# A ring of gathered expert rows with four slots in place of eight

## The chip, the cores and the metric

The kernel runs on one core of a Trainium2 chip. A time is what the device takes for one launch, in microseconds (us). A core has a matrix engine (TensorE, in the profile PE, with its weight loads as PEld), a vector engine (VectorE, DVE), an activation engine (ScalarE, ACT), a general engine that here issues the gathers (GpSimd, POOL), a sequencer that issues plain transfers (SyncE, SP), and 16 DMA engines. They run side by side and wait for each other on semaphores.

## The reference, cut to what matters

The program is one decoder layer for 1024 prompt tokens, 16 meta tokens and 64 sample tokens: an input projection, an S5 scan, a Mamba-2 scan, an output projection, and then a channel mixer with 16384 single-neuron experts. The mixer comes last, and it is where the change lies. For every token eight heads choose 16 experts each, so 128 experts per token. An expert is one row of `u` and one row of `v`, 1024 floats each:

```
def block(args):
    xb, ib, gb = args
    u = u_tab[ib]
    act = jax.nn.gelu(jnp.einsum('thkd,td->thk', u, xb).astype(F32))
    v = v_tab[ib]
    return jnp.einsum('thk,thkd->td', (gb * act).astype(v.dtype), v)
```

The output of the layer is x plus this sum, and a last RMS norm.

## The kernel before, in words

`write_program` runs five stages one after the other. The last is `route_and_experts`; it begins at about 1,880 us of the span and lasts to its end. The tokens lie in nine tiles. The first eight hold 128 tokens each, one per partition. The ninth, the sample tile, has 64 tokens, folded so that each token stands on two partitions.

For a tile the mixer goes through 128 slots (64 in the sample tile). Slot g holds, for every partition, the u row and the v row of this token's g-th expert, side by side: 128 rows of 2048 floats, 1 MiB (1,048,576 bytes). The rows lie in HBM as one table `uv`. One slot takes these steps:

- POOL, line 1576: one indirect DMA gathers the 128 rows into `ring[:, s, :]`. In front of it POOL waits for `group_done` (line 1561), that is, until the matmuls of the slot that had this place before are through.
- DVE, line 1757: when the rows have landed (wait in line 1755), a multiply and sum of the u half with the token's `h_now` gives `dot`. The trace calls it CUSTOM_DVE_ANT_0; the short READ_ACCUMULATOR behind it writes the sum.
- ACT, line 1617: gelu of `dot` gives `act_v`.
- DVE, line 1745 (`weigh`): the identity times `act_v` times the gate gives a diagonal matrix `diag`. It stands one slot late in DVE's order: `weigh(g - 1)` comes behind the dot of slot g.
- PE, line 1832: four matmul records with `diag` as weights add the v half to `acc` and then raise `group_done`.

`GROUP` is 1, so a group is a slot. `place(g)` gives slot g the ring place `g % RING_GROUPS`. The ring, `diag`, `dot`, `act_v` and the landing semaphores `rows_in` have one entry per place.

Between the slots of a tile the routing of the next tile is done, in 64 steps, one behind every second slot (`g % EVERY == EVERY - 1`, with `EVERY` 2): PE makes queries and scores (lines 1803 and 1813), ACT copies them (lines 1604 and 1607), DVE searches for the top 16 (lines 1658 to 1733). On DVE a routing step stands between the dot of an odd slot g and `weigh(g - 1)`. On PE it stands behind the matmuls of the odd slot.

The list of expert numbers is copied into `index_now` in two halves. The half for slots 64 to 127 is copied by POOL in front of gather `RING_GROUPS`, the half for slots 0 to 63 of the next tile in front of gather `GROUPS - RING_GROUPS`.

At the end of a tile PE closes the sum (line 1819), ACT and DVE norm and write it out (lines 1621 to 1623, 1766, 1768), and only then may PE open `acc` for the next tile. DVE copies `gate_now` and `h_now` (lines 1749 and 1750) ahead of the next tile's first dot. POOL doesn't wait for this: it gathers ahead for the next tile as far as the ring has places.

Of the kernel before, what the change touches and what calls it, by code (L numbers as in the profile page):

```python
# [1416 lines left out]
def route_and_experts(nc, D):  # L1417
# [11 lines left out]

    PAIR = 2 * PH  # L1430
    LEAST = -3.0e38
    RING, GROUP = 8, 1
    RING_GROUPS = RING // GROUP
    GROUPS = SLOTS // GROUP
    USES = GROUPS // RING_GROUPS
# [467 lines left out]
def write_program(nc, D):  # L1903

    with ExitStack() as ctx:
        tables = s5_tables(nc, ctx)
        project_tokens(nc, D, tables)
        s5_scan(nc, D, tables)
    mamba_scan(nc, D)
    mix_out(nc, D)  # L1910
    route_and_experts(nc, D)
# [26 lines left out]
```

How the kernel before makes its waits and increments, by code:

```python
    def link(self, ins):  # L73
        self.n += 1
        ins.then_inc(self.sem, 1)
        self.eng.wait_ge(self.sem, self.base + self.n)
# [72 lines left out]
        @block.sync  # L149
# [12 lines left out]
            def store(i, col, width, dst_cols):  # L162
                sp.wait_ge(even_free, i * 4 + 2 + 4)
                sp.wait_ge(odd_free, i * 4 + 2 + 4)
                rows = bass.ds(i * P, P)
                sp.dma_start(D["u"][rows, :], token_out[:, 0:D_MODEL]).then_inc(stored, 16)
                sp.dma_start(D["z"][rows, :], token_out[:, D_MODEL:2 * D_MODEL]).then_inc(stored, 16)
                sp.dma_start(D["dt"][rows, :], token_out[:, 2 * D_MODEL:TOKW]).then_inc(stored, 16)
                sp.dma_start(D["xbc"][:, :, dst_cols], chan_out[:, :, col:col + width]).then_inc(stored, 16)
            with sp.Fori(0, MAIN_TILES) as i:
                sp.wait_ge(x_free, i + 1)
                sp.dma_start(x[:], D["x_all"][bass.ds(i * P + P, P), :]).then_inc(x_in, 16)
                store(i, 0, P, bass.ds(i * P + N_META, P))
            store(MAIN_TILES, 0, SAMPLE, bass.ds(N_META + SEQ, SAMPLE))
            sp.dma_start(D["xbc"][:, :, 0:N_META], chan_out[:, :, SAMPLE:REST]).then_inc(stored, 16)
            sp.wait_ge(stored, 16 * (4 * TILES + 2))
            sp.wait_ge(padded, 16)
# [1 line left out]
        @block.gpsimd  # L181
# [50 lines left out]
            lre, lim = par[:, 0, :], par[:, 1, :]
            pool.wait_ge(lambda_inverted, 1)
            chain.link(nc.gpsimd.tensor_scalar(T(11), a_re, -1.0, None, ALU.add))
```

## Time and profile before

| what | us |
|---|---|
| median of 3 runs | 4732.83 |
| lowest and highest run | 4727.61, 4733.02 |
| span of the profiled execution, first to last instruction | 4728.8 |
| stage of the experts, first gather issued to end of span | 1891.4 to 4728.8 |

The span lies 4.0 us under the median of the runs and inside 1.2 us of the lowest; what lies around the span is a few us. The profiled execution's own time is not among the runs that are listed, so the span stands for it. PE was busy for 3724.3 us of the span, DVE for 2737.7, POOL for 1485.7 and ACT for 691.1. The page cuts the span into 40 slices of 118 us each. The last 24 of them are the stage of the experts.

### The profile page before, as it was taken

To read this page: it belongs to the slowest core of one execution; us is meant where nothing else is said; L and a number is where in the kernel's file an instruction comes from. 1 tells how busy PE (TensorE), PEld (TensorE's weight loads), DVE (VectorE), ACT (ScalarE), POOL (GpSimd) and SP (SyncE) were. 2 spreads that over 40 slices of the span, in tenths; PEclk is the share of its full clock that TensorE was granted. 3 is DMA by queue.
4 is the path that set the end of the run, shared out by engine and by line. 5 is a ranking of instruction groups with operands and counts; after the bars stand their busy time and mean duration, and the time that the engine had idled before them with its cause. 6 is when DMAs were issued, how large, how long until landed. Compare 5 with 4: busy or idle time off the path is not lost.

```text
span 4728.8 us, 44920 instructions
## 1 busy us (share of the span) xinstructions
PE 3724.3 (79%) x12914; PEld 1960.8 (41%) x12914; DVE 2737.7 (58%) x5963; ACT 691.1 (15%) x1844; POOL 1485.7 (31%) x1547
## 2 busy tenths in 40 slices
PE   8999590745469994887977978978878879779777
PEld 5767460723334443432532523534424325325221
DVE  1000529158831114687686785785886876867865
ACT  1110120112223220101101111111111011011110
POOL 3000310401100000444444443454444444444442
PEclk9999755867679997999999999999999999999999
DMA  4111300121131112999999999999999999999998
GB/s 161 61 40 36 75 2 2 47 95 41 34 152 67 54 44 105 411 412 395 413 418 390 415 419 393 412 421 394 416 419 394 416 413 392 415 389 414 420 401 360
DMA packets 253462, 1271.34 MB, mean 269 GB/s; under 512 B 62096, under 2 KB 92432, under 8 KB 113168
## 3 DMA queue, kind: packets, MB, share of 16 engines
q0 software_dynamic: 156672, 1140.92, 58.6%
q1 hardware_dynamic: 96576, 127.93, 8.1%
q8 instruction: 90, 1.47, 0.1%
q14 instruction: 124, 1.02, 0.1%
HBM read 1226.22 MB, written 40.09 MB: 268 GB/s over the span
## 4 chain that ended last, share of the span: by engine, by line
DMA 23%; PE 21%; DVE 8%; issue 7%; POOL 2%; ACT 0%; POOLq 0%; DVEq 0%; SPq 0%; ACTq 0%
DMA pe_ring<-in_uv,pe_index_now 20%; PE pe_acc L1832 15%; PE pe_ps_q L1803 5%; DVE pe_ring L1757 2%; DMA pe_ring<-in_uv,pe_index 2%; POOL pe_ring L1576 2%; DVE pe_work_a L1640 2%; DVE pe_diag L1745 1%; DVE pe_picked L1722 1%; PE pe_ps_s L1813 1%; PE pe_acc L1819 0%; DMA pe_w_q<-in_w_q 0%; DVE pe_top L1699 0%; ACT pe_square L1621 0%; DVE pe_dot L1757 0%
## 5 line engine op out<-in xcount | busy, mean ns | idle before, releaser
L1832 PE MATMUL pe_acc<-pe_ring,pe_diag 128*128 128x512 f32 (+1 forms) x4352 | 2069.4, 618 | 451.7 <-DVE pe_diag L1745 451.1
L1576 POOL DMA_INDIRECT pe_ring<-in_uv,pe_index_now x1024 | 1211.9, 1184 | 1304.8 <-PE pe_acc L1832 1120.5
L1757 DVE CUSTOM_DVE_ANT_0 pe_ring<-pe_ring,pe_h_now 128x1024 f32<-128x1024 f32 x1024 | 1252.7, 1224 | 553.4 <-DMA pe_ring<-in_uv,pe_index_now 550.7
L1832 PEld LDWEIGHTS pe_acc<-pe_ring,pe_diag 128*128 128x128 f32 (+1 forms) x4352 | 786.6, 192 | 1636.7 <-DVE pe_diag L1745 908.2
L1617 ACT ACTIVATE pe_act_v<-pe_dot 128x1 f32<-128x1 f32 x1088 | 220.6, 203 | 2395.1 <-DVE pe_dot L1757 2390.2
L1745 DVE TENSOR_SCALAR pe_diag<-pe_ident,pe_act_v,pe_gate_now 128x128 f32<-128x128 f32 x1024 | 355.3, 347 | 56.3 <-DVE pe_top L1686 7.4
L1803 PEld LDWEIGHTS pe_ps_q<-pe_h_t,pe_w_q 128*128 128x128 f32 x2304 | 280.7, 194 | 63.8 <-issue 61.2
L1803 PE MATMUL pe_ps_q<-pe_h_t,pe_w_q 128*128 128x128 f32 x2304 | 281.5, 277 | 2.2 <-DMA pe_w_q<-in_w_q 2.2
L372 PE MATMUL pj_bank<-pj_w_in,pj_normed_t 128*128 128x512 f32 (+1 forms) x720 | 267.7, 529 | 5.6 <-DMA pj_w_in<-in_w_in 5.6
L1392 PE MATMUL mo_ps_out<-mo_w_out,mo_both_t 128*128 128x512 f32 x576 | 251.2, 594 | 14.7 <-DVE mo_both_t L1342 11.9
L378 PE MATMUL pj_bank<-pj_normed_t,pj_w_in 128*128 128x128 f32 x1728 | 195.2, 276 | 0.0
L378 PEld LDWEIGHTS pj_bank<-pj_normed_t,pj_w_in 128*128 128x128 f32 x1728 | 193.7, 192 | 0.0
L372 PEld LDWEIGHTS pj_bank<-pj_w_in,pj_normed_t 128*128 128x128 f32 x720 | 126.6, 192 | 141.2 <-issue 141.2
L1580 POOL COPY pe_index_now<-pe_index 128x64 int32<-128x64 int32 x1 | 0.2, 236 | 567.2 <-DVE pe_index L1728 567.2
L1392 PEld LDWEIGHTS mo_ps_out<-mo_w_out,mo_both_t 128*128 128x128 f32 x576 | 108.7, 190 | 150.5 <-issue 136.5
L954 PE MATMUL m2p_a<-m2s_x_dt,m2s_decay 128*128 128x64 f32 x288 | 63.5, 422 | 106.7 <-DVE m2s_decay L850 106.7
L440 POOL MEMSET s5s_b_apart<- 128x512 f32 x1 | 0.5, 524 | 426.6 <-POOLq L108 426.6
L1392 PE MATMUL mo_ps_glu<-mo_w_glu,mo_g_t 128*128 128x512 f32 x288 | 127.9, 603 | 1.9 <-ACT mo_g_t L1323 1.9
L314 DVE COPY pj_chan_out<-pj_bank 128x512 f32<-128x512 f32 x18 | 12.5, 692 | 192.0 <-PE pj_bank L378 192.0
L777 PE MATMUL s5p_u_psum<-s5s_ident,s5s_u_rest 128*128 128x128 f32 x64 | 12.5, 278 | 136.3 <-POOL s5s_u_rest L735 136.3
L1757 DVE CUSTOM_DVE_ANT_0 pe_ring<-pe_ring,pe_h 128x1024 f32<-128x1024 f32 x64 | 78.3, 1225 | 61.7 <-DMA pe_ring<-in_uv,pe_index 61.7
L954 PEld LDWEIGHTS m2p_a<-m2s_x_dt,m2s_decay 128*128 128x128 f32 x288 | 61.8, 331 | 114.1 <-DVE m2s_decay L850 114.1
(302 smaller groups left out, 3083.0 us busy)
## 6 DMA issues: line engine op xcount, KB each, us to landing
pe_ring<-in_uv,pe_index_now POOLq DMA_INDIRECT x1024
pe_w_q<-in_w_q SPq DMA_DIRECT2D x4, 2048.0 KB, 19.9
m2s_window<-scratch_xbc SPq DMA_DIRECT2D x8, 786.0 KB, 5.1
pj_w_in<-in_w_in SPq DMA_DIRECT2D x1, 6144.0 KB, 38.6
scratch_xbc<-pj_chan_out SPq DMA_DIRECT2D x8, 768.0 KB, 5.1
pj_x<-in_x_all SPq DMA_DIRECT2D x9, 512.0 KB, 4.7
scratch_u<-pj_token_out SPq DMA_DIRECT2D x9, 512.0 KB, 2.6
scratch_z<-pj_token_out SPq DMA_DIRECT2D x9, 512.0 KB, 3.7
```

The source lines that it names most:

```text
L372: last = nc.tensor.matmul(b[:, 0:w], x_t[:, k, :], w_in[:, k, a:a + w], start=k == 0, stop=k == KT - 1)
L378: last = nc.tensor.matmul(b[:, c * P:(c + 1) * P], w_in[:, k, a:a + P], x_t[:, k, :], start=k == 0, stop=k == KT - 1)
L954: last = nc.tensor.matmul(ps_a[:, h // HPG, (h % HPG) * HD:(h % HPG + 1) * HD], decay[:, h, :], x_dt[:, h, :], start=True, stop=True)
L1392: last = T.matmul(flat(dst)[:, half * 512:half * 512 + 512], src_t[:, c, :], w[:, c, half * 512:half * 512 + 512], start=first and c == c0 ...
L1576: nc.gpsimd.indirect_dma_start(out=ring[:, s, :], out_offset=None, in_=D["uv"], in_offset=bass.IndirectOffsetOnAxis(ap=row, axis=0)).then_ ...
L1617: A(act_v[:, cols], dot[:, cols], ACT.Gelu_apprx_tanh).then_inc(act_ready, 1)
L1640: tt = lambda o, a, b, op: V.tensor_tensor(out=o, in0=a, in1=b, op=op)
L1722: chain.link(V.tensor_reduce(out=picked[:, b, :], in_=hit, axis=AX.X, op=ALU.add))
L1745: last = V.tensor_scalar(diag[:, s, 0:width], eye[:], act_v[:, s:s + 1], gates[:, col:col + 1], ALU.mult, ALU.mult)
L1757: last = V.tensor_tensor_reduce(out=ring[:, s, 0:D_MODEL], in0=ring[:, s, 0:D_MODEL], in1=tokens[:], scale=1.0, scalar=0.0, op0=ALU.mult, ...
L1803: last = T.matmul(ps_q[:, n % 2, j % UNIT, :], w_q[:, c, j * P:(j + 1) * P], h_t[:, c, :], start=c == 0, stop=c == KT - 1)
L1832: last = T.matmul(acc[0:width, b, :], diag[:, s, 0:width], ring[:, s, D_MODEL + b * 512:D_MODEL + b * 512 + 512], start=False, stop=False)
```

## The change

One constant: the ring has 4 places where it had 8. All else follows from it by the formulas that stand there.

```
     PAIR = 2 * PH
     LEAST = -3.0e38
-    RING, GROUP = 8, 1
+    RING, GROUP = 4, 1
     RING_GROUPS = RING // GROUP
     GROUPS = SLOTS // GROUP
     USES = GROUPS // RING_GROUPS
```

With it `RING_GROUPS` is 4 and `USES` is 32. `ring`, `diag`, `dot` and `act_v` have 4 entries, there are 4 semaphores `rows_in` where there were 8, and `group_done` starts at 4. POOL copies the halves of `index_now` in front of gathers 4 and 124 where it did so in front of gathers 8 and 120. The instructions and transfers are the same in kind and number.

## Rows read from the trace of the kernel before

**Rows 1.** The page, 40 slices: DMA busy in tenths, then GB/s.

```profile
DMA  4111300121131112999999999999999999999998
GB/s 161 61 40 36 75 2 2 47 95 41 34 152 67 54 44 105 411 412 395 413 418 390 415 419 393 412 421 394 416 419 394 416 413 392 415 389 414 420 401 360
```

**Rows 2.** Windows, second tile, then sample tile: busy us, PEclk, DMA share, GB/s.

```profile
2236.18:2568.56 332.38, 278.71 (x816) 131.19 (x816) 245.36 (x599) 42.79 (x151) 151.22 (x130) 0.97 0.99 408
...
4560.00:4718.70 158.70, 126.65 (x261) 32.03 (x262) 93.56 (x193) 14.27 (x66) 54.26 (x56) 0.98 0.94 390
```

**Rows 3.** Waits, 2200 to 4720 us: total us, times, longest.

```profile
POOL pe_ring L1576 <- PE pe_acc L1832: 1084.7, 679, 11.9
...
DVE pe_ring L1757 <- DMA pe_ring<-in_uv,pe_index_now: 481.2, 514, 2.6
```

**Rows 4.** Timeline (start, us, engine, line), main tile, a slot without routing.

```profile
2217.09 1.23 DVE L1757 CUSTOM_DVE_ANT_0 pe_ring<-pe_ring,pe_h_now 128x1024 f32<-128x1024 f32 x1 [1.00 <-DMA pe_ring<-in_uv,pe_index_now]
...
2218.25 0.34 DVE L1745 TENSOR_SCALAR pe_diag<-pe_ident,pe_act_v,pe_gate_now 128x128 f32<-128x128 f32 x1
...
2218.64 1.98 PE L1832 MATMUL pe_acc<-pe_ring,pe_diag 128*128 128x512 f32 x4 [0.51 <-DVE pe_diag L1745]
...
2221.44 0.94 POOL L1576 DMA_INDIRECT pe_ring<-in_uv,pe_index_now  x1 [1.55 <-PE pe_acc L1832]
```

**Rows 5.** Timeline, sample tile: last matmuls before it, then its ring refilled.

```profile
4550.89 3.70 PE L1832 MATMUL pe_acc<-pe_ring,pe_diag 128*128 128x512 f32 x8 [0.51 <-DVE pe_diag L1745]
...
4568.21 0.94 POOL L1576 DMA_INDIRECT pe_ring<-in_uv,pe_index  x1 [11.88 <-PE pe_acc L1832]
4569.93 0.94 POOL L1576 DMA_INDIRECT pe_ring<-in_uv,pe_index  x1 [0.78 <-PE pe_acc L1832]
...
4573.89 1.23 DVE L1757 CUSTOM_DVE_ANT_0 pe_ring<-pe_ring,pe_h 128x1024 f32<-128x1024 f32 x1 [1.75 <-DMA pe_ring<-in_uv,pe_index]
...
4578.19 1.23 DVE L1757 CUSTOM_DVE_ANT_0 pe_ring<-pe_ring,pe_h 128x1024 f32<-128x1024 f32 x1 [2.84 <-DMA pe_ring<-in_uv,pe_index]
...
4579.71 1.93 PE L1832 MATMUL pe_acc<-pe_ring,pe_diag 128*64 128x512 f32 x4 [0.29 <-DVE pe_diag L1745]
```

**Rows 6.** Timeline, start of the fifth tile: two gathers 2.46 us apart.

```profile
3241.19 1.11 POOL L1576 DMA_INDIRECT pe_ring<-in_uv,pe_index_now  x1 [0.81 <-POOL pe_index_now L1565]
3243.65 1.42 POOL L1576 DMA_INDIRECT pe_ring<-in_uv,pe_index_now  x1 [1.35 <-PE pe_acc L1832]
...
3247.10 1.24 DVE L1757 CUSTOM_DVE_ANT_0 pe_ring<-pe_ring,pe_h_now 128x1024 f32<-128x1024 f32 x1 [2.57 <-DMA pe_ring<-in_uv,pe_index_now]
3249.76 1.23 DVE L1757 CUSTOM_DVE_ANT_0 pe_ring<-pe_ring,pe_h_now 128x1024 f32<-128x1024 f32 x1 [1.16 <-DMA pe_ring<-in_uv,pe_index_now]
```

**Rows 7.** Timeline, a slot with a routing step on DVE.

```profile
3008.66 1.28 DVE L1757 CUSTOM_DVE_ANT_0 pe_ring<-pe_ring,pe_h_now 128x1024 f32<-128x1024 f32 x1 [0.96 <-DMA pe_ring<-in_uv,pe_index_now]
...
3012.27 0.35 DVE L1745 TENSOR_SCALAR pe_diag<-pe_ident,pe_act_v,pe_gate_now 128x128 f32<-128x128 f32 x1 [0.23 <-DVE pe_work_a L1664]
```

**Rows 8.** Timeline, change from the first tile to the second.

```profile
2219.58 1.23 DVE L1757 CUSTOM_DVE_ANT_0 pe_ring<-pe_ring,pe_h_now 128x1024 f32<-128x1024 f32 x1 [0.99 <-DMA pe_ring<-in_uv,pe_index_now]
...
2221.13 3.70 PE L1832 MATMUL pe_acc<-pe_ring,pe_diag 128*128 128x512 f32 x8 [0.50 <-DVE pe_diag L1745]
...
2236.18 1.23 DVE L1757 CUSTOM_DVE_ANT_0 pe_ring<-pe_ring,pe_h_now 128x1024 f32<-128x1024 f32 x1 [0.19 <-DVE pe_h_now L1750]
...
2243.66 1.33 POOL L1576 DMA_INDIRECT pe_ring<-in_uv,pe_index_now  x1 [0.81 <-POOL pe_index_now L1565]
...
2249.58 1.23 DVE L1757 CUSTOM_DVE_ANT_0 pe_ring<-pe_ring,pe_h_now 128x1024 f32<-128x1024 f32 x1 [2.35 <-DMA pe_ring<-in_uv,pe_index_now]
```

**Rows 9.** Timeline, first tile: the first gather that waits for a ring place.

```profile
1907.88 0.96 POOL L1576 DMA_INDIRECT pe_ring<-in_uv,pe_index_now  x1 [0.81 <-POOL pe_index_now L1565]
```

**Rows 10.** Clock: a window of the S5 stage, then matmuls behind a pause.

```profile
550.00:850.00 300.00, 139.04 (x601) 90.99 (x602) 162.89 (x263) 30.34 (x131) 33.66 (x108) 0.51 0.09 8
...
2143.07 7.20 PE L1832 MATMUL pe_acc<-pe_ring,pe_diag 128*128 128x512 f32 x12 [2.48 <-DVE pe_diag L1745]
```

More of the change, by code:

```diff
@@ L1431, in route_and_experts @@
     LEAST = -3.0e38
-    RING, GROUP = 8, 1
+    RING, GROUP = 4, 1
     RING_GROUPS = RING // GROUP
```

## The prediction

> **What bounds the kernel now.** I read the page's slices first. From the 17th slice on, the stage of the experts, the DMA engines are full nearly throughout, at 390 to 420 GB/s [rows 1]. The windows say the same of one tile: DMA share 0.99 at 408 GB/s, PE busy for 279 of 332 us, DVE for 245, POOL for 151 [rows 2]. So the stage moves 1 MiB per slot at the rate of the DMA engines: 100 us at 420 GB/s hold 40 slots, 2.49 us each, and 128 of them are 318 us of the tile's 332. The other 14 us are the change of tile, where the ring runs empty.
>
> The waits come next. POOL stands 1085 us waiting for matmuls to give back a ring place, and DVE 481 us waiting for rows to land [rows 3]. Both can only be so if the ring is always full and most of a place's time is spent queued at the DMA engines. The timeline gives the part that is not DMA. A slot's dot starts at 2217.09; the matmuls of the slot before it (its `weigh` stands behind this dot) run from 2218.64 for 1.98; POOL's next gather starts at 2221.44 [rows 4]. That is 1.55 + 1.98 + 0.82 = 4.35 us from a dot to the gather that it lets go.
>
> Here is the point on which all rests: the gather let go by dot g is not that of slot g + R in a ring of R places, but that of slot g - 1 + R, since it is slot g - 1 whose diagonal is made behind dot g. So a loop through the ring goes forward by R - 1 slots. With 8 places the loop covers 7 slots, 7 x 2.49 = 17.4 us, of which 4.35 are work and 13 are left for the gather. With 4 places it covers 3 slots.
>
> **What the change costs, step by step.** No instruction and no byte is added. What goes is the queue in front of the DMA engines. To keep 2.49 us a slot with 4 places, a gather would have to be back within 3 x 2.49 - 4.35 = 3.1 us of the start of its issue. So the price of the change is the time of a gather that finds little or nothing in front of it, L.
>
> The trace shows that at the changes of tile, where the ring had run dry. Issue at 4568.21, its dot at 4573.89: 5.68 us [rows 5]. Issue at 2243.66, dot at 2249.58: 5.92 [rows 8]. Issue at 3241.19, dot at 3247.10: 5.91 [rows 6]. These dots waited for the landing and nothing else. A gather that follows another closely takes longer: 1.72 us behind, 4569.93 to 4578.19, 8.26 us [rows 5]; 2.46 us behind, 3243.65 to 3249.76, 6.11 [rows 6]. In the new kernel the distance is about 3.5 us, so the lone gather is the nearest row. I take L = 5.9 in the eight big tiles and 5.7 in the sample tile. The bounds are 5.6 (the lowest of these rows, rounded down) and 8.26.
>
> The Trainium skill, page "DMA: Bandwidth & Descriptors", section "Anatomy of one DMA — SWDGE (gpsimd) path", gives a transfer issued by GpSimd as about 2.0 us plus its bytes at 436 GB/s, which for 1 MiB would be an estimate of 4.4 us. By it the sum below would come out 1.5 x 348 = 522 us lower, at 5444. The trace has the duration of this very gather, 5.7 to 5.9 us, and that is used.
>
> The loop of a big tile is then 4.35 + 5.9 = 10.25 us for 3 slots, 3.42 us a slot. In the sample tile it is 1.52 + 1.93 + 0.81 [rows 5] + 5.7 = 9.96, 3.32 a slot. Both are over 2.49, so the DMA engines no longer bound the stage; the latency does.
>
> What was hidden and now counts:
>
> - Routing on DVE. A routing step stands between the dot of an odd slot and the diagonal that frees a place: 3008.66 to 3012.27 where it would be 1.16 [rows 4, 7]. A tile's DVE busy is 245.4; 128 slots at 1.50 (dot start to end of diagonal, rows 4) are 192, which leaves 53, and 39 of the 64 steps have DVE work with a pause of 0.23 each behind the last link [rows 7], 9 more. These 62 us enter one of the three interleaved loops at a time, so the tile grows by 62 / 3 = 21 us.
> - Routing on PE. It stands behind matmuls of odd slots that have already given back their place; the next matmuls come 3.4 us later, when most of it is done. I cost it at 0; if each of 16 query steps held them up for 0.5 us, it would be 16 x 0.5 / 3 = 3 us a tile.
> - POOL's copy of the first half of `index_now`, now in front of gather 124: about 1.0 us (0.23 copy and 0.81 before the gather, as rows 8 and 9 show behind it), in the loop that ends with slot 127. The copy in front of gather 4 is paid at the change of tile as it was in front of gather 8.
> - Clock. Behind a pause of 2.48 us PE dropped to half its rate for a moment: 12 records took 7.20 us where 5.42 follow from 1.98 for four and 3.70 for eight [rows 4, 5, 10], so 1.8 more. Long routing steps will make such pauses; I count 14 a tile, 14 x 1.8 / 3 = 8 us, bounds 0 and 20.
>
> The change of tile. With 8 places it takes 5.25 us from the last dot (2219.58) to the end of the last matmuls (2221.13 + 3.70 = 2224.83), and 24.75 from there to the first dot that needed a freed place (2249.58) [rows 8]. This chain goes through the closing sum, the norm, the loop's jump and the next tile's first matmuls, none of which has to do with the ring's size; the four gathers made ahead land within some 7 us of the last matmuls, ahead of the first dot, 11.35 us behind them. So with 4 places the same 30.0 us separate dot 127 from dot 4. Into the sample tile it is 19.3 (4550.89 + 3.70 to 4573.89) [rows 5].
>
> The sum. Dot 4 of the first tile comes at 1907.88 [rows 9] + 5.9 = 1913.8, as the gather there is now that of slot 4. From dot 4 to dot 127 are 123 slots, 41 loops: 41 x 10.25 + 21 + 8 + 1 = 450.3. Eight times (450.3 + 5.25) is 3644.4; seven changes of 24.75 and one of 19.3 are 192.6; the sample tile has 59 / 3 = 19.7 loops of 9.96, 195.9; behind its last dot stand 5.25 and then what follows the last matmuls, 4728.8 - 4718.7 = 10.1 [rows 2]. Together 1913.8 + 3644.4 + 192.6 + 195.9 + 15.4 = 5962 us of span, 1233 above 4728.8. The median of the runs lies 4 above the span, so the time is 5966. All through, 0.1 us more in the loop is 348 loops x 0.1 = 35 us.
>
> **Rivals.**
>
> *A gather in a thin queue is slow every time.* For it: the second gather behind the dry ring took 8.26 us though only one was ahead of it [rows 5]. Against it: at 2.46 us distance it was 6.11 [rows 6]. If it were 7.5, between these two, the time is 5966 + 1.6 x 348 = 6523. The loops also bunch behind long routing steps, which brings some gathers closer than 3.4 us; that share is in my own range up to L = 6.5.
>
> *PE falls to 1.2 GHz for much of the stage.* PE would be busy for 2 of 3.4 us, not 2 of 2.5. For it: the S5 stage ran at granted 0.51 with PE busy for 139 of 300 us [rows 10]. Against it: the expert tiles hold 0.97 [rows 2], and slow matmuls make PE busier. At half the slots slow, each 1.72 us longer, it is 0.86 x 348 = 299 more, 6265; with all slow, 6564. The Trainium skill, page "TensorE: Matmul & The Clock Gate", section "HAM oscillation — how this bites in real kernels", says that a loop in which each round of matmuls waits for a transfer can lose the fast clock in every round; by that rule the result is one of these two.
>
> *The queue was only slack (the other side, not slower).* If a gather with an empty queue came back within 3.1 us, three slots would cover the loop and the time would stay at 4733, or gain a little. It decides at L = 3.1. For it: 4 MiB of places against 2.49 us a slot looks ample. Against it: no gather in rows 5, 6 and 8 is under 5.68.
>
> *The change does not take hold.* `place` could hand out more places than the ring has, or an index copy could come in a wrong order and wait. All formulas use `RING_GROUPS`, 128 and 64 are multiples of 4, and the routing is done by slot 109, ahead of gather 124. I give this next to nothing.
>
> **How the numbers follow.** The forecast 0.68, the slow gather 0.13, the clock 0.16, no loss 0.03 with the change that doesn't take hold in it. The forecast alone reaches from 5800 (L = 5.6, no loss of clock: 104 + 64 less) to 6175 (L = 6.5, 209 more). To hold the time 8 times in 10 the range takes in the clock's case with half the slots slow and some mix of both: 5800 to 6420. Runs of this kernel spread by 0.1%, and 0.2% (9 us) is about what a measurement can tell from no change. Faster 0.01, within 0.2% 0.02, slower 0.97.
>
> **What the changed profile would show.** Dots of a tile without routing 3.4 us apart on average, and the gather behind a matmul 0.8 us after its end; from issue to dot 5.6 to 6.5. A tile of about 480 us; DMA share near 0.66 and 280 GB/s; DVE's wait for rows up by more than 100 us a tile; PEclk at 0.9 or more. With the issue-to-dot time over 7, the slow gather is right; with PEclk near 0.75 the clock is. If a tile takes 335 us, the whole argument of the loop is wrong; if it takes about 368 (10.25 / 4 = 2.56 a slot), the loop covers 4 slots and not 3.

## The result, and the profile after

| | us |
|---|---|
| before, median of 4 runs | 4732.93 (4727.61 to 4733.89) |
| changed, median of 4 runs | 6238.77 (6217.6 to 6246.21) |
| span of the profiled execution, changed | 6244.3 |
| predicted | 5966, range 5800 to 6420 |

The changed kernel is slower by a factor of 1.318, 95% interval 1.3155 to 1.3205. That is 1506 us more, where 1233 were forecast: the time lies in the range, but above what the forecast case alone reached (5800 to 6175).

The page of the changed kernel first, its slices and the group of the expert matmuls.

```profile
PEclk9996576779988988987988888898898898888879
DMA  3112012131127767777767776776777777677677
GB/s 137 46 42 57 3 32 81 36 130 54 64 83 259 270 252 265 271 260 258 283 248 265 269 262 251 275 265 246 277 277 259 264 276 255 245 278 261 252 264 276
...
L1832 PE MATMUL pe_acc<-pe_ring,pe_diag 128*128 128x512 f32 (+1 forms) x4352 | 2553.2, 728 | 1467.9 <-DVE pe_diag L1745 1465.6
```

From the 13th slice on (a slice is now 156 us), the DMA engines move 245 to 283 GB/s where they moved 390 to 420 in most slices [rows 1], and the bytes are the same. PEclk stands at 8 and 9 tenths, in two slices at 7. The windows of the second tile and of the sample tile say it in numbers (busy us, granted clock, DMA share, GB/s):

```profile
2406.50:2920.40 513.90, 343.66 (x815) 147.61 (x816) 248.96 (x600) 42.56 (x151) 137.00 (x130) 0.86 0.72 263
6006.50:6234.00 227.50, 144.53 (x260) 35.55 (x260) 93.34 (x193) 13.63 (x65) 66.09 (x60) 0.89 0.77 279
```

The second tile takes 513.9 us in place of 332.4 [rows 2], with DVE busy for almost the same 249 us: the work is the same, the waits grew. PE is busy for 344 us in place of 279 with the same matmuls, as part of them ran at the low clock: the granted clock is 0.86 in place of 0.97.

The waits from 2200 us on (total, times, longest):

```profile
POOL pe_ring L1576 <- PE pe_acc L1832: 2689.2, 919, 10.6
...
DVE pe_ring L1757 <- DMA pe_ring<-in_uv,pe_index_now: 1821.8, 829, 7.9
```

They are those of [rows 3], larger: POOL waits for a place, DVE for rows, now without a full DMA queue between the two. Four steps of one loop from the timeline, in a stretch without routing (start, us, engine, line):

```profile
2870.32 1.22 DVE L1757 CUSTOM_DVE_ANT_0 pe_ring<-pe_ring,pe_h_now 128x1024 f32<-128x1024 f32 x1 [1.67 <-DMA pe_ring<-in_uv,pe_index_now]
2871.47 0.34 DVE L1745 TENSOR_SCALAR pe_diag<-pe_ident,pe_act_v,pe_gate_now 128x128 f32<-128x128 f32 x1
...
2871.86 1.98 PE L1832 MATMUL pe_acc<-pe_ring,pe_diag 128*128 128x512 f32 x4 [1.18 <-DVE pe_diag L1745]
...
2874.66 1.33 POOL L1576 DMA_INDIRECT pe_ring<-in_uv,pe_index_now  x1 [2.22 <-PE pe_acc L1832]
...
2880.53 1.23 DVE L1757 CUSTOM_DVE_ANT_0 pe_ring<-pe_ring,pe_h_now 128x1024 f32<-128x1024 f32 x1 [2.10 <-DMA pe_ring<-in_uv,pe_index_now]
```

The dot of slot 118 at 2870.32 lets matmuls of slot 117 run at 2871.86; their end lets the gather of slot 121 go at 2874.66; its dot is at 2880.53. That is 10.2 us for three slots, 3.40 a slot, as the forecast's loop (10.25) without routing and at the fast clock.

**The loop, taken over all slots.** If the n-th gather of the trace is paired with the n-th dot, the n-th diagonal and the n-th four matmul records, the five parts of the loop can be averaged over the eight big tiles. This table holds them for most kernels of this study (us; "a slot" is the mean distance of two dots; "early" has the diagonal of slot g behind its own dot, see below).

| kernel | dot to diagonal | to matmuls | matmuls | to next issue | issue to dot | sum | a slot | sum / a slot |
|---|---|---|---|---|---|---|---|---|
| before, 8 places | 2.03 | 1.07 | 1.97 | 0.92 | 11.68 | 17.66 | 2.54 | 6.95 |
| changed, 4 places | 2.01 | 0.36 | 2.38 | 0.85 | 6.22 | 11.83 | 3.94 | 3.00 |
| 2 places | 2.00 | 0.08 | 3.71 | 0.84 | 5.59 | 12.23 | 12.21 | 1.00 |
| 4, added matmul | 2.01 | 0.53 | 2.02 | 0.85 | 5.88 | 11.30 | 3.76 | 3.00 |
| 4, gathers held apart | 2.18 | 0.44 | 2.43 | 1.21 | 5.89 | 12.16 | 4.05 | 3.00 |
| 4, routing last | 1.50 | 0.21 | 2.23 | 0.86 | 6.27 | 11.08 | 3.69 | 3.00 |
| 4, early | 2.29 | 0.41 | 2.19 | 0.87 | 7.46 | 13.23 | 3.31 | 4.00 |
| 4, early, routing last | 1.92 | 0.22 | 2.14 | 0.88 | 7.57 | 12.73 | 3.18 | 4.00 |
| 8, early | 2.33 | 0.98 | 2.00 | 0.89 | 13.94 | 20.14 | 2.54 | 7.94 |

The last column is no proof. The sum runs from the dot of slot g to that of slot g - 1 + R (g + R in "early"), so by the pairing alone it must come out near R - 1 (or R). What shows that this loop sets the pace is how closely its links follow each other. In the changed kernel a gather is issued 0.81 us (median) behind the end of the matmuls paired with it, and in 95 of 100 cases within 1.1 us; paired one slot wrongly, it would be off by 3.9. And 918 of the 992 dots from the fifth slot of a tile on waited for the landing of their rows, where it was 592 of 960 (from the ninth on) before. The divisor itself is tested by the first two experiments.

### The profile page after: what moved, and what is told of

The parts are those of the page before. It is cut to its first block, busy times and chain, and to the rows that moved or that the text cites. A ratio compares the mean times of both kernels' runs of the same rounds, so it can differ in the third digit from the quotient of the medians.

```text
span 6244.3 us, 45048 instructions
## 1 busy us (share of the span) xinstructions
PE 4222.3 (68%) x12914; PEld 2077.4 (33%) x12914; DVE 2768.8 (44%) x5963; ACT 688.0 (11%) x1844; POOL 1408.0 (23%) x1547
## 4 chain that ended last, share of the span: by engine, by line
DMA 31%; PE 20%; issue 11%; DVE 7%; POOL 1%; POOLq 0%; ACT 0%; DVEq 0%; SPq 0%; ACTq 0%
DMA pe_ring<-in_uv,pe_index_now 29%; PE pe_acc L1832 18%; DMA pe_ring<-in_uv,pe_index 2%; DVE pe_diag L1745 2%; PE pe_ps_q L1803 1%; DVE pe_ring L1757 1%; POOL pe_ring L1576 1%; DVE pe_work_a L1640 1%; DVE pe_work_a L1664 1%; DVE pe_picked L1722 0%; DVE pe_best_i L1663 0%; DVE pe_dot L1757 0%; DVE pe_best_i L1674 0%; PE pe_acc L1819 0%; DVE pe_pos L1704 0%
## 5 line engine op out<-in xcount | busy, mean ns | idle before, releaser
L1832 PE MATMUL pe_acc<-pe_ring,pe_diag 128*128 128x512 f32 (+1 forms) x4352 | 2553.2, 728 | 1467.9 <-DVE pe_diag L1745 1465.6
L1757 DVE CUSTOM_DVE_ANT_0 pe_ring<-pe_ring,pe_h_now 128x1024 f32<-128x1024 f32 x1024 | 1254.2, 1225 | 1977.2 <-DMA pe_ring<-in_uv,pe_index_now 1974.6
L1832 PEld LDWEIGHTS pe_acc<-pe_ring,pe_diag 128*128 128x128 f32 (+1 forms) x4352 | 892.6, 223 | 3028.7 <-DVE pe_diag L1745 2223.1
L1576 POOL DMA_INDIRECT pe_ring<-in_uv,pe_index_now x1024 | 1125.0, 1099 | 2839.1 <-PE pe_acc L1832 2728.7
L1392 PE MATMUL mo_ps_out<-mo_w_out,mo_both_t 128*128 128x512 f32 x576 | 252.8, 597 | 15.7 <-DVE mo_both_t L1342 11.9
L1757 DVE CUSTOM_DVE_ANT_0 pe_ring<-pe_ring,pe_h 128x1024 f32<-128x1024 f32 x64 | 78.3, 1225 | 131.0 <-DMA pe_ring<-in_uv,pe_index 131.0
L1576 POOL DMA_INDIRECT pe_ring<-in_uv,pe_index x64 | 69.8, 1091 | 164.6 <-PE pe_acc L1832 161.9
```

The costliest lines, as they stand in the source:

```text
L1392: last = T.matmul(flat(dst)[:, half * 512:half * 512 + 512], src_t[:, c, :], w[:, c, half * 512:half * 512 + 512], start=first and c == c0 ...
L1576: nc.gpsimd.indirect_dma_start(out=ring[:, s, :], out_offset=None, in_=D["uv"], in_offset=bass.IndirectOffsetOnAxis(ap=row, axis=0)).then_ ...
L1757: last = V.tensor_tensor_reduce(out=ring[:, s, 0:D_MODEL], in0=ring[:, s, 0:D_MODEL], in1=tokens[:], scale=1.0, scalar=0.0, op0=ALU.mult, ...
L1832: last = T.matmul(acc[0:width, b, :], diag[:, s, 0:width], ring[:, s, D_MODEL + b * 512:D_MODEL + b * 512 + 512], start=False, stop=False)
```

## The experiments

**Two places.** The edit:

```
-    RING, GROUP = 4, 1
+    RING, GROUP = 2, 1
```

> Two places, order as in the changed kernel. Theory (loop covers R - 1 = 1 slot): each slot takes one whole loop with an empty DMA queue: 2.0 to the diagonal, 0.1, 3.5 for matmuls at the low clock, 0.85, 5.7 for the gather: 12.1 us a slot, about 15,100 us in all. If the loop covered 2 slots: some 6.1 us a slot, about 8,600 us. If the rate of the DMA engines had anything to do with it, the share of the DMA engines would not fall to a fifth.

Measured: 15,078.5 us (one run), against 15,100 for a loop of one slot and 8,600 for one of two. Dots in a window of its trace:

```profile
5100.39 1.23 DVE L1757 CUSTOM_DVE_ANT_0 pe_ring<-pe_ring,pe_h_now 128x1024 f32<-128x1024 f32 x1 [10.03 <-DMA pe_ring<-in_uv,pe_index_now]
...
5101.94 3.52 PE L1832 MATMUL pe_acc<-pe_ring,pe_diag 128*128 128x512 f32 x4 [7.74 <-DVE pe_diag L1745]
5106.27 0.94 POOL L1576 DMA_INDIRECT pe_ring<-in_uv,pe_index_now  x1 [10.33 <-PE pe_acc L1832]
5111.68 1.23 DVE L1757 CUSTOM_DVE_ANT_0 pe_ring<-pe_ring,pe_h_now 128x1024 f32<-128x1024 f32 x1 [9.80 <-DMA pe_ring<-in_uv,pe_index_now]
```

One dot, one set of matmuls, one gather, one dot, with nothing beside them: 11.3 us. The gather alone is 5.4 from issue to dot, and 5.59 on average over the big tiles. The matmuls take 3.5 in place of 1.98: with pauses of nearly 8 us in front of them PE stays near its low clock (granted 0.59 over a whole tile of this run). The time fits the divisor R - 1 and not R, and the trace gives the lower end of the gather's price.

**The diagonal behind its own dot.** The lag of one slot is what makes it R - 1, if the reasoning holds. This kernel takes the lag away and leaves four places:

```
                         route(k + 1, g // EVERY, True)
-                    if g:
-                        weigh(g - 1)
-                weigh(groups - 1)
+                    weigh(g)
```

> Four places, but the diagonal of slot g is made behind its own dot (and its routing step), no longer behind the dot of slot g + 1. Theory (the loop through a ring of R places covers R - 1 slots only because the diagonal comes one slot late): the loop now covers 4 slots. In the changed kernel it is, by its trace, 2.01 from dot to diagonal, 0.36 to the matmuls, 2.40 of matmuls, 0.85 to the next issue and 6.2 back to the dot, 11.8 us for 3 slots. Here the dot to diagonal is 0.35 longer (DVE waits for ACT), the gathers come closer and take some 6.8, PE waits less: 12.2 us for 4 slots, 3.05 each, some 403 us a tile in place of 514, about 5300 us in all. Rival (the four places as such, or the rate of gathers with few of them queued, set the pace): the time stays at 6240 or grows by up to 0.35 x 348 = 120 us.

Measured: 5572.08 us (5553.97 to 5585.6), ratio to before 1.1786 (1.1758 to 1.1814). The rival is out: 667 us less than the changed kernel with the same four places. One loop, from the dot of slot 115 to that of slot 119 (the matmuls stand in line 1830 here):

```profile
2715.34 1.22 DVE L1757 CUSTOM_DVE_ANT_0 pe_ring<-pe_ring,pe_h_now 128x1024 f32<-128x1024 f32 x1 [0.85 <-DMA pe_ring<-in_uv,pe_index_now]
...
2716.84 0.35 DVE L1745 TENSOR_SCALAR pe_diag<-pe_ident,pe_act_v,pe_gate_now 128x128 f32<-128x128 f32 x1 [0.27 <-ACT pe_act_v L1617]
...
2717.24 1.98 PE L1830 MATMUL pe_acc<-pe_ring,pe_diag 128*128 128x512 f32 x4 [0.71 <-DVE pe_diag L1745]
...
2720.03 0.94 POOL L1576 DMA_INDIRECT pe_ring<-in_uv,pe_index_now  x1 [1.76 <-PE pe_acc L1830]
...
2727.21 1.23 DVE L1757 CUSTOM_DVE_ANT_0 pe_ring<-pe_ring,pe_h_now 128x1024 f32<-128x1024 f32 x1 [0.71 <-DMA pe_ring<-in_uv,pe_index_now]
```

That is 11.9 us, and four slots share it. The size was missed by 270 us. On average the loop is 13.2 us and not 12.2: the gathers took 7.46 from issue to dot (6.8 expected) and the wait in front of the matmuls was 0.41. At 3.3 us a slot 7.46 means 2.3 gathers under way on average, so each stands behind part of another one; the shorter the distance of the slots, the more of the gain the gathers take back.

**Routing behind the diagonal.** In the changed kernel the routing step stands between the dot and the diagonal. Here only that order is changed:

```
+                    if g:
+                        weigh(g - 1)
                     if more and g % EVERY == EVERY - 1:
                         route(k + 1, g // EVERY, True)
-                    if g:
-                        weigh(g - 1)
                 weigh(groups - 1)
```

> The changed kernel, but DVE makes the diagonal of slot g - 1 ahead of the routing step that follows the dot of slot g. The routing is no longer between a dot and the gather that it lets go. Theory (62 us of routing a tile enter the loop of 3 slots and also scatter the gathers): the mean loop falls from 11.8 by 0.51, and by some 0.3 more as gathers and matmuls come more evenly: 11.0 us, 3.67 a slot, 33 us a tile less, about 5970. Rival (the routing only moves: the next dot waits for it by as much): no change within 30 us of 6240.

Measured: 5946.77 us (5927.8 to 5986.9), ratio 1.2564 (1.2538 to 1.259): 292 us less than the changed kernel, near the 5970 expected. From dot to diagonal it is 1.50 in place of 2.01, and the matmuls come at less scattered times: 2.23 in place of 2.38, 0.21 in place of 0.36 in front of them. The gathers did not get shorter (6.27).

**Both at once.** The diagonal of slot g directly behind its own dot, then the routing step:

```
+                    weigh(g)
                     if more and g % EVERY == EVERY - 1:
                         route(k + 1, g // EVERY, True)
-                    if g:
-                        weigh(g - 1)
-                weigh(groups - 1)
```

> Four places, the diagonal of slot g directly behind its own dot, and the routing step behind that. The run with the diagonal behind dot and routing step took 5572, its loop 13.2 us for 4 slots (2.24 from dot to diagonal, 0.42, 2.2 of matmuls, 0.87, 7.45 back). Theory (loop of R slots, routing out of it): 0.39 less for the routing and 0.2 less for the gathers, 12.6 us, 3.15 a slot, 18 us a tile less, about 5430. Rival (the routing only moves): 5572 and no change.

Measured: 5445.32 us (5439.8 to 5452.76), ratio 1.1518 (1.1501 to 1.1536). As expected. With no change but two orders on DVE, 793 of the 1506 us that the smaller ring cost are back.

**More work for PE outside the loop.** This is the test of the clock. Behind the matmuls of each slot, after the place is given back, comes one matmul with a diagonal of zeros, which adds nothing to the sum (the line that matters; the zeros are written once, ahead of everything):

```
                     last.then_inc(group_done, 1)
+                    T.matmul(acc[0:width, 0, :], zero[:, 0:width], x_now[:, 0:512], start=False, stop=False)
```

> The changed kernel plus one matmul with a diagonal of zeros behind the matmuls of each slot, after the slot's place is given back: PE gets 0.86 us more work a slot, outside the loop. Theory (the granted clock of 0.86 and not a busy PE makes matmuls 2.40 us in place of 1.98 and adds part of the 0.3 us in front of them): granted clock at 0.95 or more, the loop 0.5 us shorter, 0.5 x 348 = 175 us less, about 6065. Rival (the clock is a side effect, the loss is in the gathers): no gain, or up to 100 us slower where the added matmul stands in front of the next slot's.

Measured: 6078.92 us (6056.92 to 6104.45), ratio 1.2871 (1.2847 to 1.2896): 160 us less than the changed kernel, with more work. The window of its second tile:

```profile
2386.10:2874.90 488.80, 402.13 (x1074) 179.69 (x1072) 249.39 (x599) 42.56 (x151) 134.34 (x130) 0.96 0.78 277
```

Granted clock 0.96, matmuls 2.02 in place of 2.38. The wait in front of them rose to 0.53 by the added matmul, so the gain is less than the clock's whole price. But the gathers fell as well, from 6.22 to 5.88, which the clock does not explain by itself. By the table this is the larger part: 0.34 of the 0.53 us that the loop lost, against 0.19 for the matmuls and the wait in front of them together. In the changed kernel 988 gathers had a dot that waited for their rows (the 1083 of the expectation below counts nearly all). Of these, 199 were issued less than 2.3 us behind the one before and took 7.5 us on average, the others 5.9; here there were 22 such. An added matmul of 0.86 us also keeps the ends of two slots' matmuls apart. The next run separates this from the clock.

**Gathers held apart, clock left alone.** POOL fills a spare tile behind each gather and waits for that (the tile and its semaphore are declared elsewhere):

```
+                    nc.gpsimd.memset(spare[:], 0.0).then_inc(spaced, 1)
+                    pool.wait_ge(spaced, k * GROUPS + g + 1)
```

> The changed kernel, and behind each gather POOL fills a spare tile with zeros (1024 floats a partition, about 1 us) and waits for it, so that no two gathers are issued less than some 2.4 us apart. PE's work and its clock are left as they are. In the changed kernel 199 of 1083 gathers were issued less than 2.3 us behind the one before and took 7.5 us, the others 5.9. Theory (gathers are slow where they come bunched, whatever the clock): issue to dot falls from 6.2 to 5.9, granted clock in the tiles stays near 0.86 and matmuls at 2.4; 0.3 x 348 = 100 us less, minus what the held gathers lose, 6140 to 6200. Rival (the gathers were better in the run with added matmuls because PE ran at the fast clock): issue to dot stays at 6.2, and the time is 6240 to 6300.

Measured: 6368.55 us (6345.12 to 6396.61), ratio 1.3489 (1.3463 to 1.3516). No gather came less than 2.7 us behind another, and they took 5.89 on average, with PE at 2.43 and a granted clock of 0.87 in this window:

```profile
2421.80:2939.00 517.20, 338.82 (x816) 145.79 (x816) 264.83 (x600) 42.49 (x151) 267.85 (x258) 0.87 0.75 262
```

So the theory on the gathers holds: they are slower where they come bunched, and the clock has no part in that. The time went the other way, 130 us up and not 40 to 100 down: the fill holds POOL longer than counted (0.36 us more from matmuls to issue), and it slows DVE's diagonals, which adds 0.17 (last section). As a cure it costs more than it brings.

**Eight places in pairs.** The bytes of the kernel before, the number of steps of the changed one:

```
-    RING, GROUP = 4, 1
+    RING, GROUP = 8, 2
```

> Eight places as before the change, but used in groups of two (GROUP 2): two gathers, two dots, one gelu, two diagonals, eight matmuls, one return. So the bytes of the ring are those of the kernel before, and the number of steps in the loop that of the changed one. Theory (the loop covers groups minus one): 3 groups = 6 slots for 2.5 of dots, 0.1, 0.7 of diagonals, 3.7 of matmuls, 0.8, 8.4 for two gathers behind each other, and 1.0 of routing: 17.2 us, 2.87 a slot against 2.54 before, so about 350 us more than before, 5080. Rival (what counts is the MiB that the ring holds): 4730.

Measured: 5564.38 us (5556.21 to 5574.36), ratio 1.1772 (1.1754 to 1.179). The rival is out: 8 MiB of places do not give 4730. The first dots of groups three apart, and between them the gather that joins them:

```profile
4116.12 1.22 DVE L1757 CUSTOM_DVE_ANT_0 pe_ring<-pe_ring,pe_h_now 128x1024 f32<-128x1024 f32 x1 [6.05 <-DMA pe_ring<-in_uv,pe_index_now]
...
4119.07 5.40 PE L1832 MATMUL pe_acc<-pe_ring,pe_diag 128*128 128x512 f32 x8 [3.44 <-DVE pe_diag L1745]
...
4125.28 0.94 POOL L1576 DMA_INDIRECT pe_ring<-in_uv,pe_index_now  x1 [8.45 <-PE pe_acc L1832]
...
4126.52 1.85 POOL L1576 DMA_INDIRECT pe_ring<-in_uv,pe_index_now  x1 [0.30 <-issue]
...
4134.91 1.23 DVE L1757 CUSTOM_DVE_ANT_0 pe_ring<-pe_ring,pe_h_now 128x1024 f32<-128x1024 f32 x1 [5.68 <-DMA pe_ring<-in_uv,pe_index_now]
```

18.8 us for three groups, so six slots. The expectation had 17.2 for it and missed the time by 480 us: here the matmuls took 5.40 in place of 3.7 and the two gathers 9.6 from the first issue to the dot in place of 8.4. Over all big tiles it is 3.26 us a slot, 19.6 a loop, with 4.2 for the matmuls and 10.4 for the two gathers, so most of what was missed lies in the gathers. Why two gathers take that long here was not tested.

**Eight places, early.** The kernel before with the diagonal behind its own dot (the edit is that of four places, early):

> The kernel before (8 places) with the diagonal behind its own dot. Theory (its stage is bound by the DMA engines, the loop has slack): no change within 10 us inside the tiles; at each change of tile the last matmuls end about 2 us sooner and one more gather can be under way, so 0 to 25 us less in all, 4708 to 4733. Rival (the 0.35 us for which DVE now waits in every slot is missing where routing fills DVE): up to 40 steps x 0.35 x 8 = 110 us slower.

Measured: 4717.56 us (4710.91 to 4722.21, 9 runs) against 4729.85 of before in the same rounds, ratio 0.9972 (0.9962 to 0.9982). By its order the loop covers eight slots and not seven, and a slot still takes 2.54: the one more slot of the loop went into the queue in front of the DMA engines, 13.94 from issue to dot in place of 11.68. Slack in a loop that does not bind brought 12 us in all, within what was expected. In the profiled executions 4 us of it lie at the changes of tile (230.9 us for all eight, from dot 127 to dot 8, where it was 235.1).

**Eight places, early, routing last:**

> Eight places, diagonal directly behind its own dot, routing step behind that. Theory (bound by the DMA engines inside the tiles; the gain of the run with the diagonal behind dot and routing, 12 us, comes from the changes of tile): the same gain, 4710 to 4722. Rival (routing in the loop had cost DMA time even with 8 places, where the loop was near its limit late in a tile): 20 us or more below 4717.

Measured: 4726.98 us (4722.62 to 4732.55, 11 runs), ratio 1.0 (0.9991 to 1.0009). Neither expectation holds: the 12 us of the run before did not come again. In the profiled executions the loss lies inside the tiles (2424.0 us from dot 8 to dot 127, all eight, against 2414.0) and not at their changes (229.5 against 230.9). Why the order that saved 127 us with four places costs 9 with eight was not followed up, and so the 12 us of slack are not more than one order's result.

**Eight places, early, two tiles in one round of DVE's loop.** The change of tile is where the DMA engines run dry in the stage of the experts (beside the order above, this is the edit):

```
-            with dve.Fori(0, MAIN_TILES) as k:
-                tile(k, GROUPS, True)
+            with dve.Fori(0, MAIN_TILES // 2) as k:
+                tile(k * 2, GROUPS, True)
+                tile(k * 2 + 1, GROUPS, True)
```

> Eight places, diagonal behind its own dot and routing step (4718 us), and DVE's loop over the tiles has two tiles in one round, four rounds. Theory (the 4.3 us between the norm's last step and the copy of the gates, which the profile calls issue, are DVE's jump at the end of its loop, and lie on the chain of the tile change while the DMA engines run dry): four of eight jumps go, up to 4 x 4.3 = 17 us less, 4700 to 4710. Rival (something else on that chain is as late, as PE's or POOL's own jump): 4718, no change.

Measured: 4703.77 us (4700.0 to 4706.05, 5 runs) against 4727.84, ratio 0.9949 (0.9936 to 0.9963). DVE at a change of tile inside a round, then at one between rounds:

```profile
2224.47 1.28 DVE L1766 SCALAR_TENSOR_TENSOR pe_out<-pe_acc,pe_end_stat,pe_final_w 128x1024 f32<-128x1024 f32 x1
2225.67 0.22 DVE L1749 COPY pe_gate_now<-pe_gate 128x128 f32<-128x128 f32 x1
...
2552.32 1.28 DVE L1766 SCALAR_TENSOR_TENSOR pe_out<-pe_acc,pe_end_stat,pe_final_w 128x1024 f32<-128x1024 f32 x1
2558.02 0.23 DVE L1749 COPY pe_gate_now<-pe_gate 128x128 f32<-128x128 f32 x1 [4.42 <-issue]
```

Inside a round the copy follows at once; between rounds it waits 4.42 us, which the profile calls issue. Four such waits are 17.7 us, and the kernel is 14 us below the one with one tile in a round. From dot 127 to dot 8 it is 25.8 us inside a round and 29.4 between rounds, so 3.6 of each wait came through. This version beats both kernels of the change: 24 us (0.5%) below the one before.

## Why the prediction was right or wrong

**Right: what the ring's size sets.** The loop of R - 1 slots gave the time with 2 places (15,078 us where 15,100 was expected and a loop of two slots would give 8,600). Taking the lag of the diagonal away, which makes it R slots, brought 667 us with the same four places. With 8 places 11.68 of 17.66 us in the loop were time at the DMA engines, twice what a lone gather takes; with 4 this queue is gone and the latency of the loop sets the pace. This one effect was priced at 1233 us, and 1506 were measured with no instruction and no byte changed; the rest is in the two sizes below.

**Right: the fixed parts.** From dot to diagonal 1.98 was forecast (1.50 and 62 / 128 of routing) and 2.01 measured; 0.82 from matmuls to issue, 0.85 measured. That routing enters the loop was shown by taking it out (292 us less). PE's routing was costed at 0 to 3 us a tile.

**Wrong in size: the clock.** The forecast counted 14 long routing pauses a tile and 8 us for them, 0.20 a loop, with bounds 0 and 20. Measured were 0.40 more for the matmuls alone, 16 us a tile, and part of the 0.31 more in front of them. The granted clock of the second tile is 0.86 where 0.9 or more was forecast. The error is in what counts as a pause. Every slot now leaves PE idle between its matmuls, not only the slots with long routing steps:

```profile
2446.81 3.70 PE L1832 MATMUL pe_acc<-pe_ring,pe_diag 128*128 128x512 f32 x8 [0.51 <-DVE pe_diag L1745]
...
2454.97 3.78 PE L1832 MATMUL pe_acc<-pe_ring,pe_diag 128*128 128x512 f32 x4 [4.45 <-DVE pe_diag L1745]
```

Eight records in 3.70 at 2.4 GHz, then, behind 4.45 us of nothing, four records in 3.78 at 1.2 GHz. These four belong to slot 12 of the second tile; the granted clock is 1.00 in the first row's stretch and 0.50 in the second's. In the slots of a tile that run beside PE's queries (16 to 47) 11% of the sets of matmuls took over 2.1 us; in the slots 48 to 109, where PE has next to nothing but the slots and DVE's routing makes the pauses long, 47%; in the last slots, with no routing at all, 30%; and in the first 16, behind the change of tile, 49%. The rival of the clock had priced half of the slots slow at 299 us; over the eight big tiles 36% of the sets took over 2.1 us, against 5% before. The run with the added matmul confirms it by its clock of 0.96 and its 2.02. The Trainium skill, page "TensorE: Matmul & The Clock Gate", section "HAM oscillation — how this bites in real kernels", describes this: a loop whose matmuls wait for a transfer loses the fast clock round after round. The two rows agree with it; the tiles as a whole do so only in part, as 36% of the sets were slow and not all.

**Wrong in size: the gather.** L was taken as 5.9 and measured as 6.22 in the big tiles, 0.32 x 328 = 105 us. The lone gather was read rightly (5.59 with two places, 5.9 for those that came more than 2.3 us apart). What failed is the step that put all gathers at a distance of 3.5 us: 199 of the 988 came closer than 2.3 and took 7.5. The prediction named that bunching under the slow gather and left it to its range. That the gathers as such would be slow (7.5 each) is refuted.

**Small: the change of tile.** From the end of the last matmuls to dot 4 it was 23.0 us on average of the first seven, where 24.75 was carried over; 12 us less in all. Most of it is a wait that the forecast carried over as fixed: in front of DVE's copy of the gates, where the profile says issue, the changed kernel stood 1.7 to 3.5 us and the kernel before 4.3. Why it is shorter is open.

The terms add up: 0.85 x 328 = 279 us from the loop of the big tiles (0.40 - 0.20 for the matmuls, 0.32 for the gather, 0.31 in front of the matmuls, 0.02 for the rest), 15 from the sample tile (3.58 a slot against 3.32), less 12 at the changes of tile, is 282 (what else differed, an earlier first dot, a shorter change into the sample tile and two tiles with slow last matmuls, cancels to within 1 us), and the span is 6244.3 - 5962 = 282 above the forecast.

How much of the 0.31 in front of the matmuls is clock and how much PE's routing was not tested by a run, but the trace says something. The wait is 0.54 for even slots beside the queries, where routing stands in front of them, and 0.11 for even slots behind them. Of 0.36 on average, 0.25 passed while the matmuls of the slot ahead still ran, 0.23 of it while that set was a slow one (over 2.1 us). So slow sets have the larger part of it.

## What to carry to other kernels

Ask of a ring not how many buffers it has but how many steps its loop covers: follow one buffer from the instruction that frees it to the one that frees it again, and count which slot each wait belongs to. A result used one slot late takes a buffer from the ring, and any work that stands between the landing and the release counts in full once the DMA queue is no longer full. Price the loop by the latency of a lone transfer, measured where the ring had run dry, and add to it what the pauses do to PE's clock and what bunching does to the transfers; these two were 0.7 of 11.8 us here and most of the miss.

## What the runs showed of the hardware that was not expected

- The price of a gather of 1 MiB depends on the distance to the one ahead. It is 5.59 us with nothing under way (two places), 5.9 at more than 2.3 us behind another, 7.2 at 1.9 to 2.3, 7.6 at 1.6 to 1.9 and 8.6 below that, from 11 gathers (changed kernel, by the distance of issue, gathers whose dot waited for them).
- A fill on POOL slows DVE's diagonals and not its dots. Lines by form of the run with the gathers held apart, then of the changed kernel (xcount, busy us, mean ns):

```profile
L1761 DVE CUSTOM_DVE_ANT_0 pe_ring<-pe_ring,pe_h_now 128x1024 f32<-128x1024 f32 x896 | 1100.8, 1229 | 1700.1 <-DMA pe_ring<-in_uv,pe_index_now 1698.2 <-DVE pe_h_now L1754 1.3
...
L1749 DVE TENSOR_SCALAR pe_diag<-pe_ident,pe_act_v,pe_gate_now 128x128 f32<-128x128 f32 x896 | 450.3, 507 | 49.3 <-DVE pe_top L1690 6.4 <-DVE pe_work_b L1696 6.4 <-DVE pe_work_a L1668 6.4
```

```profile
L1757 DVE CUSTOM_DVE_ANT_0 pe_ring<-pe_ring,pe_h_now 128x1024 f32<-128x1024 f32 x896 | 1097.4, 1225 | 1728.2 <-DMA pe_ring<-in_uv,pe_index_now 1725.6 <-DVE pe_h_now L1750 1.3
...
L1745 DVE TENSOR_SCALAR pe_diag<-pe_ident,pe_act_v,pe_gate_now 128x128 f32<-128x128 f32 x896 | 312.6, 349 | 49.3 <-DVE pe_top L1686 6.4 <-DVE pe_work_b L1692 6.4 <-DVE pe_best L1669 6.4
```

  507 ns in place of 349 for the diagonal, 1229 in place of 1225 for the dot.
- Between two rounds of its loop DVE stood 4.3 to 4.5 us in the kernel before and in "eight places, early", 1.7 to 3.5 in the changed kernel, and not at all where the next tile stood in the same round.
